# Sixty-four bytes between the weights' ring and the tiles behind it

### What does this kernel compute?

```python
def modulate(x, gain, shift, scale):
    return rms_norm(x, gain) * (1.0 + scale[:, None]) + shift[:, None]

def swiglu(h, w1, w3, w2):
    return (jax.nn.silu(h @ w1) * (h @ w3)) @ w2

# in a layer, with m the modulation (silu(c) @ ada_w + ada_b):
x = x + 0.5 * m[:, 2] * swiglu_2(modulate_2(x, norm_g[i, 0], m[:, 0], m[:, 1]),
                               ffn_w_gate[i, 0], ffn_w_up[i, 0], ffn_w_down[i, 0])
```

### What was edited?

A tile of 64 bytes on every partition, which nothing reads or writes, is declared behind the weights' ring. Everything declared later, with the tiles that `over` makes there, lies 64 bytes further; `w_lo`, `raw` and `w_hi` stay where they are.

```diff
         self.w_lo = self.over("w_lo", 0, [P, SLOTS, UNIT, P], F32R)
         self.raw = sb("raw", [P, SLOTS, UNIT * P])
         self.w_hi = sb("w_hi", [P, SLOTS, UNIT, P], F32R)
+        sb("spacer", [P, 16])
         self.ada_w = sb("ada_w", [P, ADA_SLOTS, D])
         self.ada_raw = sb("ada_raw", [P, self.n_ada])
```

### What does the profiler show before the change?

The page is one execution under the profiler, slowest core; times in us unless marked ns, Lnnn a source line. Parts: engine busy times, 40 slices in busy tenths (PEclk is TensorE's granted clock), DMA queues, the critical chain, the costliest instruction groups (busy, mean ns, idle before and its releaser), DMA issues.

```text
span 2891.9 us, 62197 instructions
## 1 busy us (share of the span) xinstructions
PE 2778.2 (96%) x24780; PEld 2701.5 (93%) x24780; DVE 2292.8 (79%) x3694; ACT 1494.6 (52%) x2523; POOL 456.7 (16%) x455
## 2 busy tenths in 40 slices
PE   5999989999999999999999999999999999999998
PEld 5999977999999998789999998899988999999998
DVE  7999776579978786666898898899878889777654
ACT  3446655564454465554545446544776644544542
POOL 0025011010110210200004011202047101102102
PEclk9999999999999999999999999999999999999999
DMA  8995403459967652235787894499421589675453
GB/s 336 368 369 199 154 14 120 154 187 343 342 224 292 227 175 75 75 113 179 273 335 252 308 332 166 148 340 337 160 96 64 192 305 347 213 271 211 139 184 129
DMA packets 173163, 632.29 MB, mean 219 GB/s; under 512 B 19216, under 2 KB 19600, under 8 KB 172560
## 3 DMA queue, kind: packets, MB, share of 16 engines
q1 hardware_dynamic: 124128, 450.82, 43.2%
q10 hardware_dynamic: 48816, 178.41, 17.1%
HBM read 628.10 MB, written 1.05 MB: 218 GB/s over the span
## 4 chain that ended last, share of the span: by engine, by line
PE 78%; DVE 13%; ACT 6%; issue 2%; DMA 1%; POOL 0%; ACTq 0%; DVEq 0%; SPq 0%; POOLq 0%
PE psum L608 23%; PE psum L609 23%; PE psum L610 23%; DVE w_lo L578 5%; DVE qkv L1468 1%; ACT w_hi L566 1%; DVE ada_w L658 1%; DVE xl L2753 1%; PE psum L1849 1%; ACT sm L2345 1%; PE psum L631 1%; DMA raw<-stream_dram 1%; PE psum L616 0%; DMA ada_w<-ada_dram 0%; PE psum L2522 0%
## 5 line engine op out<-in xcount | busy, mean ns | idle before, releaser
L608 PE MATMUL psum<-h_hi,w_hi 128*128 128x256 f32 (+1 forms) x4464 | 1255.5, 281 | 4.3 <-DVE w_lo L578 1.6
L610 PE MATMUL psum<-h_lo,w_hi 128*128 128x256 f32 (+1 forms) x4464 | 1247.6, 279 | 0.0
L609 PE MATMUL psum<-h_hi,w_lo 128*128 128x256 f32 (+1 forms) x4464 | 1247.5, 279 | 0.0
L578 DVE TENSOR_TENSOR w_lo<-raw,w_hi 128x1024 fp32r<-128x1024 f32 x852 | 1084.9, 1277 | 155.1 <-ACT w_hi L566 154.0
L566 ACT ACTIVATE w_hi<-raw 128x1024 fp32r<-128x1024 f32 x852 | 876.8, 1055 | 370.2 <-DMA raw<-stream_dram 183.3
L608 PEld LDWEIGHTS psum<-h_hi,w_hi 128*128 128x128 f32 x4464 | 840.7, 188 | 12.6 <-DVE h_lo L1216 5.4
L609 PEld LDWEIGHTS psum<-h_hi,w_lo 128*128 128x128 f32 x4464 | 841.4, 188 | 0.6 <-issue 0.5
L610 PEld LDWEIGHTS psum<-h_lo,w_hi 128*128 128x128 f32 x4464 | 840.4, 188 | 0.0
L609 PE MATMUL psum<-u_hi,w_lo 128*128 128x256 f32 x1584 | 441.5, 279 | 0.0
L610 PE MATMUL psum<-u_lo,w_hi 128*128 128x256 f32 x1584 | 441.4, 279 | 0.0
L608 PE MATMUL psum<-u_hi,w_hi 128*128 128x256 f32 x1584 | 441.1, 279 | 0.0
(11 more groups left out here) (458 smaller groups left out, 3563.2 us busy)
## 6 DMA issues: line engine op xcount, KB each, us to landing
raw<-stream_dram SPq DMA_DIRECT2D x852, 512.0 KB, 4.2
ada_w<-ada_dram ACTq DMA_DIRECT2D x328, 512.0 KB, 5.5
tmp<-c_dram ACTq DMA_DIRECT2D x8, 512.0 KB, 4.0
x<-x_dram SPq DMA_DIRECT2D x1, 1024.0 KB, 10.0
ctx_x<-ctx_dram ACTq DMA_DIRECT2D x1, 1024.0 KB, 4.7
means<-means_dram ACTq DMA_DIRECT2D x1, 1024.0 KB, 5.1
out_dram<-tmp SPq DMA_DIRECT2D x4, 256.0 KB, 2.4
const<-const_dram SPq DMA_DIRECT2D x1, 785.0 KB, 13.5
```

Source lines behind the costliest of these rows:

```text
L578: p.nc.vector.tensor_tensor(p.w_lo[:, slot].rearrange("p k m -> p (k m)"), p.raw[:, slot], p.w_hi[:, slot].rearrange("p k m -> p (k m)").b ...
L608: mm(out, p.w_hi[:, slot, k], hi, start=start, stop=False, skip_group_check=skip)
L609: mm(out, p.w_lo[:, slot, k], hi, start=False, stop=False, skip_group_check=skip)
L610: return mm(out, p.w_hi[:, slot, k], lo, start=False, stop=stop, skip_group_check=skip)
```

### How long did it take before?

| what | value |
|---|---|
| median of three runs | 2,887.86 us (2,880.85 to 2,889.33) |
| profiled execution | 2,893.72 us, span 2,891.9 us |
| TensorE matmul busy | 2,778.2 us (96%), granted clock 0.989 |
| VectorE busy | 2,292.8 us (79%) |
| ScalarE busy | 1,494.6 us (52%) |
| GpSimd busy | 456.7 us (16%) |
| DMA | 632.29 MB, mean 219 GB/s |

### Faster or slower?

Change in run time: +1.2%.

With the spacer the kernel took 2,922.94 us (median of four runs, 2,920.96 to 2,928.60), against 2,888.60 us before in the same comparison: a ratio of 1.0121, with a 95% interval of 1.0101 to 1.0141. It became slower by some 34 us.

A forecast was written before the change was run, and what follows sets the result against it. The prediction took TensorE to bound the kernel nearly everywhere, busy 96% of the span. With 0 us removed and 0 us added it forecast 2,887 us, with a range of 2,858 to 2,908 us.

The forecast's parts named there:

- TensorE bounds the kernel nearly everywhere: Whole kernel: TensorE busy 96% of the span, its three weight passes alone holding 69% of the chain that ended last.
- The change adds no instruction, no transfer and no wait; the split of the weights stays as it is: Weights' ring: only addresses behind it move by 64 bytes; the split (1,055 ns ScalarE, 1,277 ns VectorE, 852 times each) stays.
- The address isn't what separates these two: Products of u with the weights: 0.113 us apart early, 0.117 us late, at the same relative address of the tile.
- 0 us removed and 0 us added: Whole kernel: the forecast's sum of the change's effects, hence 2,887 us; within 0.3% had chance 0.58.
- The way to a slower end: TensorE's 20,448 products: moved operands collide with weight loads, 0.004 us each, 82 us, end 2,970 us; slower chance 0.20.
- the opposite sign: TensorE's products: the late pace becomes the early one, giving about 2,810 us; chance of faster by over 0.3% 0.22.

### Why was the prediction wrong?

**The main cause.** The spacer slows TensorE itself. Products that follow each other at once started 117.0 ns apart on average before and 118.8 ns apart after it; compared one by one over 19,669 of them that is 35.3 us, of which 8.0 us came back in other steps of the two profiled executions. What does it is the distance between the activations that TensorE streams and the ring of the weights: with 64 bytes put ahead of the ring, so that both move together, the kernel took 0.9984 of the time before, and with the activations and what lies behind them moved by 64 bytes against the ring 1.0178 of it. That these 35.3 us are so near the 34.3 us by which the median rose is partly luck, since the time before isn't fixed: its median was 2,888.60 us over the four runs beside the change, and 2,875.34 and 2,882.64 us over 16 and 19 runs in later comparisons. Against the 2,875.34 us the moved activations cost 48.5 us.

**"TensorE bounds the kernel nearly everywhere"** was right, and is the reason why 1.8 ns on a product can be seen at all: they come back 19,669 times.

**"The change adds no instruction, no transfer and no wait; the split of the weights stays as it is"** was right. The counts are the same, and the split, the rounding and the products of `ada` kept their durations within 3 ns.

**"The address isn't what separates these two"** is the step that failed, by what was concluded from it. The prediction saw that the same products of u with the same tiles started 0.113 us apart early and 0.117 us late, and took that as a sign that addresses matter little. The observation holds: at one and the same distance TensorE has two steady paces, 113.3 and 117.8 ns, and one execution falls into them in other stretches than another. But it doesn't follow that the distance is without effect. The distance decides which paces there are. At the distance of before there are these two; 64 bytes further the fast one is not seen in any long stretch, and the slow one is 118.7 ns; with 32 bytes it is 120.0 ns; with 256 bytes the old two are back, and the time too (1.0001). All rows read before the change came from one layout. A quantity that varies there for one reason says nothing of what another layout does to it. So the sum "0 us removed and 0 us added" put what the new place costs TensorE at nothing, where 1.8 ns a product was measured.

**The way to a slower end, "the moved operands collide with the weight loads, and each of 20,448 products costs 0.004 us more",** named the right operands and nearly the right count, and a size that was too large: it measured 1.8 ns on average instead of 4, and 34 us instead of 82. More than 4 ns, namely 5.3, were lost only on the fifth that ran at the fast pace of 113.3 ns before (3,982 of 19,669, 21.2 us); the rest lost 0.9 ns each (14.2 us). That it is a collision with the weight loads was not shown. (By the same sum the opposite sign would give 2,805 us, not "about 2,810".)

**The range, 2,858 to 2,908 us,** was drawn for no effect. Its upper end left room for 21 us; the measured 2,922.94 us lies 15 us above it.

**What is shown and what is argued.** Shown is that the distance between ring and activations counts, that the pace goes with the streamed operand (with the activations u and the tiles that share their space moved, and the activations h left in place, u had 118.7 ns and h its old paces, 117.2 ns on average, in one execution), and that the paces don't need another engine: in both kernels there is a stretch near the end in which VectorE, ScalarE and the transfers rest, and the pace there is as elsewhere, 117.8 ns before and 118.6 ns after. The windows of it, before and then changed (stretch, its length, then busy time, with the number of instructions, of TensorE's products, its weight loads, VectorE, ScalarE and GpSimd, the granted clock, and the DMA's share and rate):

```profile
2870.00:2875.00 5.00, 5.00 (x45) 5.00 (x44) 0.00 (x0) 0.00 (x0) 0.70 (x1) 1.00 0.00 0
```

```profile
2898.00:2903.00 5.00, 5.00 (x44) 5.00 (x43) 0.00 (x0) 0.00 (x0) 0.00 (x0) 1.00 0.00 0
```

VectorE and ScalarE have 0.00 us in them, and the DMA's share is 0.00; only TensorE still touches the ring, with its weight loads. These two windows show the smaller loss alone, 0.9 ns, since the kernel before ran at its slow pace there. That the fast pace needs no other engine either shows in the kernel with 256 bytes of spacer, in the same stretch near its end:

```profile
2860.00:2865.00 5.00, 5.00 (x47) 5.00 (x46) 0.48 (x1) 0.00 (x0) 0.00 (x0) 1.00 0.00 0
```

It holds 47 products at the fast pace, where the slow one has 45. That the weight loads meet the read of the columns in SBUF is therefore a likely cause, but it was only argued: no run took the loads away.

### What carries over to other kernels?

Where TensorE streams one operand while it loads the next weights, the distance between the two in SBUF is a parameter of the kernel, even if nobody chose it: here 1.0001 to 1.0234 of the time before, from a spacer of 32 to 256 bytes between them. So a change that resizes or adds any tile between them can also move the pace, and an experiment should keep that distance, or move it by an amount that was seen to change nothing (256 bytes here), before a small difference is credited to something else. Read the pace from the starts of consecutive products, not from the busy share, which was 96% in all of this.

### What did the runs show of the hardware?

TensorE locks into a steady pattern of starts, which lasts for hundreds of products: every 340 ns three products at the fast pace (113 113 114), a pattern of nine steps at 117.8 ns, one of about five at 118.7 ns and one of six at 120.0 ns, all at a granted clock of 1.00 in those windows. The fast and the slow one occur in one execution, and in the three traced executions with the distance of before (as it was, with the ring moved along, and with 256 bytes) they have different places and shares: 3,982, 6,425 and 7,797 products at the fast pace. The kernel before spreads over 2,861 to 2,894 us, the changed one, in four runs, only over 2,921 to 2,929 us. The change of paces is a part of that spread and not all of it: the spans of the three executions were 2,891.9, 2,871.7 and 2,879.0 us, so the one with most of the fast pace was not the shortest. It had the lowest granted clock of the three, 0.987, against 0.989 and 0.991; 0.004 of the span is some 12 us. What selects between the two paces was not found.

The Trainium skill, page "TensorE: Matmul & The Clock Gate", section "Back-to-back issue gap", gives the distance of isolated products at the full clock as N / 2.4 + 2.5 ns; by it 256 columns take an estimated 109.2 ns. The fastest steady pace in these traces, where every product has a weight load of its own, is 113.3 ns, and the others are 117.8, 118.7 and 120.0 ns; for this kernel the measured ones count.

The Trainium skill, page "SBUF — State Buffer", section "SBUF: two separate sides", says that contention on the engines' side arises only at the port pair that VectorE and GpSimd share, and that TensorE, ScalarE and VectorE's own port pair never wait on anyone. No run here shows TensorE waiting for another engine's access; but its pace does depend on where its own operands lie, by 0.9 to 5.4 ns a product for 64 bytes.
